# Two-layer diffusion trunk: order of the attention units, lag of the masked values, and the engine of the grouped mask

### What does this kernel compute?

```python
# layer 0
o_a = from_blocks(lax.map(lambda qb: dense_attend(qb, k_all, v_all, scale_a), to_blocks(q_a)))          # A
o_b = neighbourhood_attention(q_b, k_b, na_heads(vn), kc_b, vc_b, idx, bias)                            # B
# layer 1, windowed heads                                                                                 C
valid = ((s_pos[:, None, :] >= 0) & (s_pos[:, None, :] < s)
         & (jnp.abs(t[:, :, None] - s_pos[:, None, :]) <= GQA_WINDOW))
s_band = jnp.where(valid, s_band, -jnp.inf)
p = jax.nn.softmax(jnp.concatenate([s_band, s_ctx, s_sink], axis=-1), axis=-1).astype(v.dtype)
# layer 1, differential heads                                                                             D
p = jax.nn.softmax(s, axis=-1)
w = (p[:, :, 0] - lam * p[:, :, 1]).astype(v.dtype)
return jnp.einsum('bhqk,bkhe->bqhe', w, v)
# both layers
o = jnp.concatenate([o_long, o_short], axis=-1) @ p['w_out']
x = x + g1 * o
x = x + g2 * swiglu(modulate(x, norm2), w_gate, w_up, w_down)
```

### What does the change do?

Three things are done. The units of a short stream no longer follow those of the long one: its two context units come first, and its masked units are spread between the long stream's 18. The first pair of layer 0 keeps the old order, and the last pair of layer 1 has the two context units, then the long stream, then the masked units. The values of a masked unit come LA + 1 = 4 steps after its scores in layer 0 and 5 steps after in layer 1, not LA, and so two values can fall into one step. The triangle multiplies of kind C are issued on VectorE. The steps at which a stream's accumulator is read, the queries are loaded and the bias tables are built follow the new order.

```diff
@@ class AttPlan
-                    us = stream_units(kind, ci)
-                    self.first[s] = len(self.units)
-                    for i, u in enumerate(us):
-                        self.units.append((s, i == 0, i == len(us) - 1, *u))
+                ua, ub = [[(s - 1 + k, i == 0, i == n - 1, *u) for i, u in enumerate(us)] for k, us, n in
+                          [(k, us, len(us)) for k, us in enumerate([stream_units(x, ci) for x in (('A', 'B') if l == 0 else ('D', 'C'))])]]
+                if (self.pos.get(ci), h) == (0, 0):
+                    self.units += ua + ub
+                elif l == 1 and (ci, h) == (ords[-1], 7):
+                    self.units += ub[:2] + ua + ub[2:]
+                else:
+                    self.units += ub[:2]
+                    rest = ub[2:]
+                    for i, u in enumerate(ua):
+                        self.units.append(u)
+                        k = (i + 1) * (len(rest) + 1) // (len(ua) + 1)
+                        while len(ub) - 2 - len(rest) < k:
+                            self.units.append(rest.pop(0))
+                    self.units += rest
...
+        self.vat, self.vstep, before = {}, {}, {}
+        for g, u in enumerate(self.units):
+            kind = self.streams[u[0]][0]
+            st = max(g + ((LA + 1 if l == 0 else 5) if u[4] else LA), before.get(kind, 0) + (1 if u[1] else 0))
+            assert st < g + 6
+            before[kind] = st
+            self.vat.setdefault(st, []).append(g)
+            self.vstep[g] = st
+        self.done = {s: self.vstep[g] for s, g in self.last.items()}
...
-        g += 2 if l == 0 else 5
+        g += 2 if l == 0 else 6
...
-            g = self.last[s] + LA
+            g = self.done[s]
             self.fin1.setdefault(g, []).append(s)
             if kind != 'D' and h % 2 == 1:
-                self.fin2.setdefault(g + 2, []).append(s)
+                after = [self.done[x] for x in range(s + 1, len(self.streams)) if self.streams[x][0] == kind][:1]
+                self.fin2.setdefault(min([g + 2] + [max(x - 1, g) for x in after]), []).append(s)
...
@@ pe, att_stage
-                if 0 <= g - LA < G:
-                    values(g - LA)
+                for v in A.vat.get(g, []):
+                    values(v)
@@ dve, att_stage
+                    if tabs and kind == 'C':
+                        free(e, g % NS, (l, 'u', g))
+                        for off, w, m in tabs:
+                            p = PT[l][g % 6][:, off:off + w]
+                            ins = TT(p, p, MAT[f'tri{m}'], ALU.mult)
+                        ins.then_inc(PMC.h, PMC.up((l, g)))
@@ pool, att_stage
-                if l == 1 and g < G:
-                    s, first, last, pcs, tabs, width = A.units[g]
-                    if tabs:
-                        free(e, g % NS, (l, 'u', g))
-                        for off, w, m in tabs:
-                            p = PT[l][g % 6][:, off:off + w]
-                            ins = e.tensor_tensor(p, p, MAT[f'tri{m}'], ALU.mult)
-                        ins.then_inc(PMC.h, PMC.up((l, g)))
```

More of the change, by code:

```diff
@@ L270, in __init__ @@
         self.last = {u[0]: g for g, u in enumerate(self.units) if u[2]}
+        self.first = {u[0]: g for g, u in enumerate(self.units) if u[1]}
+        self.vat, self.vstep, before = {}, {}, {}
[7 more added lines that the diff above has]
+        self.done = {s: self.vstep[g] for s, g in self.last.items()}
         self.jobs, self.at = [], {}
@@ L301, in __init__ @@
                 if kind == 'D' and h % 2 == 1:
-                    todo.append((self.last[s] + LA + 9, ('T', ci, h // 2), 0, 1))
+                    todo.append((self.done[s] + 9, ('T', ci, h // 2), 0, 1))
         nk = ('F', l, 0)
@@ L356, in __init__ @@
                 if kind == 'A' and self.pos[ci] == 0:
-                    self.EBAT[self.first[s] + 8] = h
-                    self.spq.setdefault(2 if h < 2 else self.first[s - 4] + 12, []).append(('lib', h))
+                    self.EBAT[self.first[s - 2 if h else s] + (14 if h else 8)] = h
+                    self.spq.setdefault(2 if h < 2 else self.first[s - 6 if h > 2 else 0] + (16 if h > 2 else 10), []).append(('lib', h))
         for s in range(len(self.streams)):
@@ L1410, in att_stage @@
                     if g in A.EBAT:
+                        hh, h = h, A.EBAT[g]
                         if h == 0:
@@ L1419, in att_stage @@
                         TT(EB[h % 2][:, 896:1472], ebf[:, 192:768], namt[:, 896:1472], ALU.mult).then_inc(EBM.h, EBM.up((h, 1)))
+                        h = hh
+                    if tabs and kind == 'C':
[4 more added lines that the diff above has]
+                        ins.then_inc(PMC.h, PMC.up((l, g)))
                     if tabs and kind == 'B':
@@ L1824, in load_q @@
                     p = [x for x in range(s) if A.streams[x][0] == 'B' and A.streams[x][1] < 4 and A.streams[x][2] % 2 == h % 2][-1]
-                    gl = [x for x in range(A.first[p], A.last[p] + 1) if A.units[x][4]][-1]
+                    gl = [x for x in range(A.first[p], A.last[p] + 1) if A.units[x][0] == p and A.units[x][4]][-1]
                     e.wait_ge(PM.h, PM[l, gl])
@@ L1840, in att_stage @@
             for g in range(A.END):
[L1841 to L1846, removed]
+                if g - 3 in A.EBAT:
+                    h = A.EBAT[g - 3]
+                    e.wait_ge(EBM.h, EBM[h, 1])
+                    e.dma_start(out=eb_d[h], in_=EB[h % 2]).then_inc(EBS[h % 2].h, EBS[h % 2].up(h))
                 for ev in A.spq.get(g, []):
```

### What did one profiled run look like?

The page is one execution under the profiler, slowest core; times in us unless marked ns, Lnnn a source line. Parts: engine busy times, 40 slices in busy tenths (PEclk is TensorE's granted clock), DMA queues, the critical chain, the costliest instruction groups (busy, mean ns, idle before and its releaser), DMA issues.

```text
span 2815.8 us, 47079 instructions; the slowest of 8 cores (2791.4 to 2815.8 us)
## 1 busy us (share of the span) xinstructions
PE 2327.9 (83%) x13072; PEld 1141.4 (41%) x13072; DVE 962.6 (34%) x1768; ACT 1333.5 (47%) x2547; POOL 603.3 (21%) x760
## 2 busy tenths in 40 slices
PE   0667748688888899999995777778888888999999
PEld 0222223244444347544442333445555443444444
DVE  2545423333334323232323776122222232323221
ACT  0555549789999411111112434777777771111110
POOL 5244311000010001101003663333233420110000
PEclk9988879899999999999997998899999889999999
DMA  8677679655447453531325331865445635423111
GB/s 142 137 142 136 110 117 137 116 123 110 103 120 183 144 173 100 132 107 38 99 74 144 94 94 42 101 74 89 87 90 81 110 88 172 146 60 90 53 53 53
DMA packets 292036, 299.98 MB, mean 107 GB/s; under 512 B 113424, under 2 KB 201616, under 8 KB 290832
## 3 DMA queue, kind: packets, MB, share of 16 engines
q1 hardware_dynamic: 146384, 220.63, 26.4%
q0 software_dynamic: 145408, 76.35, 22.3%
HBM read 316.20 MB, written 82.31 MB: 142 GB/s over the span
## 4 chain that ended last, share of the span: by engine, by line
PE 61%; issue 9%; ACT 9%; DVE 7%; DMA 6%; SPq 4%; POOL 3%; ACTq 0%; DVEq 0%; POOLq 0%
PE pb L1036 23%; PE pb L1056 11%; PE pb L945 6%; ACT arena L1172 6%; PE pb L910 4%; PE pb L906 4%; PE pb L832 4%; PE pb L938 4%; PE pb L962 2%; POOL arena L1661 2%; SPq L1766 1%; DMA arena<-qa_s 1%; DMA arena<-xT 1%; SPq L1756 1%; DMA xs<-arena 1%
## 5 line engine op out<-in xcount | busy, mean ns | idle before, releaser
L1172 ACT ACTIVATE arena<-pb 128x512 bf16<-128x512 f32 (+2 forms) x1568 | 803.0, 612 | 125.9 <-PE pb L910 64.5
L1036 PE MATMUL pb<-arena 128*128 128x512 bf16 (+1 forms) x3168 | 652.2, 369 | 2.5 <-DVE arena L754 2.3
L945 PE MATMUL pb<-arena 128*128 128x512 bf16 (+5 forms) x1136 | 377.2, 353 | 157.3 <-POOL arena L1661 89.4
L1036 PEld LDWEIGHTS pb<-arena 128*128 128x128 bf16 x3168 | 310.7, 98 | 341.8 <-issue 8.6
L1236 ACT ACTIVATE arena<-pb 128x512 bf16<-128x512 f32 (+1 forms) x198 | 113.5, 573 | 534.7 <-PE pb L1036 534.5
L704 POOL TENSOR_TENSOR arena<-arena 128x512 bf16<-128x512 f32 (+1 forms) x152 | 150.2, 993 | 929.4 <-PE pb L1036 577.1
L910 PE MATMUL pb<-arena 128*128 128x512 bf16 (+5 forms) x880 | 325.2, 382 | 11.6 <-DMA arena<-qb_s 9.3
L1056 PE MATMUL pb<-arena 128*128 128x512 bf16 (+1 forms) x1584 | 324.5, 367 | 5.9 <-DVE arena L1508 5.9
L832 PE MATMUL pb<-arena 128*128 128x512 bf16 (+1 forms) x936 | 245.7, 413 | 70.2 <-DVE arena L754 44.2
L1508 DVE TENSOR_TENSOR arena<-pb,arena 128x512 bf16<-128x512 f32 (+1 forms) x198 | 131.0, 662 | 493.0 <-PE pb L1036 472.1
L938 PE MATMUL pb<-arena 128*128 128x129 bf16 x2304 | 240.5, 230 | 17.0 <-ACT arena L1172 15.7
(11 more groups left out here) (124 smaller groups left out, 2134.1 us busy)
## 6 DMA issues: line engine op xcount, KB each, us to landing
arena<-xs SPq DMA_DIRECT2D x288, 256.0 KB, 3.2
arena<-l_ada_w POOLq DMA_DIRECT2D x48, 512.0 KB, 7.6
xs<-arena SPq DMA_DIRECT2D x96, 256.0 KB, 2.3
arena<-xT SPq DMA_DIRECT2D x88, 256.0 KB, 4.1
wg_s<-l_ffn_w_gate POOLq DMA_DIRECT2D x44, 256.0 KB, 6.8
wd_s<-l_ffn_w_down POOLq DMA_DIRECT2D x44, 256.0 KB, 6.6
arena<-wg_s SPq DMA_DIRECT2D x44, 256.0 KB, 4.6
arena<-wd_s SPq DMA_DIRECT2D x44, 256.0 KB, 10.1
```

What stands on the lines that cost most here:

```text
L945: ins = e.matmul(pb[bb][:, c0:c1], v, P[:, off:off + c1 - c0], start=(first and i == 0), stop=fin, skip_group_check=True)
L1036: ins = e.matmul(pb[b][:, 0:N], w[:, fs, c * 128:(c + 1) * 128], h[:, c, 0:N], start=(c == 0), stop=(c == 7))
L1172: e.activation(PT[l][g % 6][:, 0:width], pb[b][:, 0:width], AF.Exp, scale=SC[kind]).then_inc(FREE_A[b].h, FREE_A[b].up((l, 'u', g)))
```

### How fast was the old version?

| | |
|---|---|
| median of 3 runs | 2813.46 us (2808.73 to 2822.48) |
| the profiled execution | 2817.38 us; span of its slowest core 2815.8 us |
| spans of the eight cores | 2791.4 to 2815.8 us |
| mean granted TensorE clock of the cores | 0.936 to 0.943 |
| TensorE busy | 2327.9 us (83%) |
| ScalarE busy | 1333.5 us (47%) |
| VectorE busy | 962.6 us (34%) |
| GpSimd busy | 603.3 us (21%) |
| GpSimd, the triangle multiplies (L1661) | 240, 107.7 us busy, mean 476 ns |

### What did the forecast say?

Layer 1 was taken as bounded by ScalarE's work plus two remaining waits, 494 of 560 us, and layer 0 by a nearly full ScalarE. 2813 - 56 (layer 1) - 10 (layer 0) = 2747 us, range 2715 to 2785.

### What happened to the run time?

New time over old: 1.0149, so slower.

| | before | changed |
|---|---|---|
| median | 2814.99 us (4 runs, 2808.73 to 2822.48) | 2859.38 us (4 runs, the lowest 2853.31) |
| ratio | 1 | 1.0149, 95% interval 1.0114 to 1.0185 |
| the profiled execution | 2817.38 us, span 2815.8 us | 2858.16 us, span 2856.6 us |

The changed kernel is 1.5% slower. One of its four executions, of 3102 us, fell into the chip's slower state, in which some cores show a lower granted clock, and every ratio here is of the other, fast executions.

A forecast was written before the change was run, and what follows sets the result against it.

The forecast's parts named there:

- the price of the handover: Layer 1: TensorE waits for the accumulator between one short stream's last values and the next one's first; 10 us charged.
- a rise was thought possible: Layer 1: the granted clock of 0.90 may rise with a denser TensorE; nothing counted for it.
- A gain of 10 us: Layer 0's attention, some 500 us, multiply already on VectorE: a steadier mix wins back about 10 us.
- a steadier mix of units: Layer 0: the reason given for winning back about 10 us of some 500 us.
- 95.2 of 100 us busy: Layer 0, mid-stage: ScalarE's busy time, given as why little can be won back.
- The 89.4 us of TensorE's waits for GpSimd: Layer 1: masked units' values wait 89.4 us for GpSimd's multiplies; all taken as removed, though not all becomes time.
- 56 us: Layer 1's forecast gain: at most 66 of 560 us can go, with 10 us charged for accumulator waits.
- The cap: Layer 1: ScalarE's 429 us plus waits of 50 and 15 make 494 us, so at most 66 of 560 can go.
- The slower side: Both layers: masked multiplies queue on VectorE with accumulator evictions; 72 stalls of 1.5 us add 108 us, about 2832 us; chance 0.05.
- The queue blamed: VectorE, both layers: masked multiplies queue in order with accumulator evictions, possibly stalling TensorE 1.5 us per stream pair.
- TensorE's small present waits for ScalarE of 15.7 us: TensorE's waits on such steps before the change, 15.7 us, given as why the slower outcome was unlikely.
- The chance of 0.05: Whole kernel: the probability given to a slower result, against 0.88 for faster and 0.07 for within half a per cent.

### Why was the prediction wrong?

**The outcome and its main cause.** The forecast was 2747 us, 2.4% faster; the kernel took 2859 us, 1.5% slower than the 2815 us before. The cause is the new order of units: it leaves one step (the scores of one tile) between the last product of a short stream and the first product of the next, which go to the same accumulator bank, at 31 places in each layer. ScalarE and VectorE must read the bank in between, and TensorE waited for them 133.1 us (61.7 in layer 0, 71.4 in layer 1) for the logarithms and 18.1 us for the copies. With the order alone put back the kernel took 2771 us, 0.9818 of the time of the kernel before, run beside it. With the streams still interleaved but eight long units behind the last masked one, those waits for the logarithms fell to 11.9 us and the kernel took 2789 us, 0.9888. So neither the later values nor VectorE's multiplies made it slower, and of what the new order cost the handover is most. Interleaving itself, with the handover wide, still left the kernel 0.7% behind the old order, 17 us; waits at the long stream's own accumulator in layer 0, which is then turned over in three steps, are over 8 us of it, and the rest stays open.

**The step that failed: the price of the handover.** The prediction saw that the short stream's last values would stand close ahead of the next short stream's first, and charged 10 us for it, in layer 1 alone. The runs have 77.6 us of waits there and 73.6 us in layer 0, which was charged nothing. Over the 31 tight handovers of layer 1 the charge is 0.3 us each, less than a read itself takes (0.59 to 0.68 us); measured were 2.5 us each. What counts is when the read starts. ScalarE and VectorE take their work in order, and ScalarE, the fuller engine, has its backlog in front: three exponentials, 1.57 us, in the layer 0 case, or the wait of 2.98 us for a chain of sums of squares plus two exponentials in layer 1. The mean wait for the logarithm was 61.7 / 27 = 2.3 us and 71.4 / 29 = 2.5 us. In layer 1 this mean is of two kinds: 14 waits behind an odd differential head, with its chain, took 3.9 to 4.1 us each, and the other 15 took 0.7 to 1.1 us. With the logarithm of the sums of squares three steps later in the changed kernel the wait fell to 14.3 us, but the wait for VectorE's copy, still behind the chain, rose from 6.2 to 42.9 us, and the kernel took 2846 us.

**What a stall costs beside its length.** Nothing was charged for the clock, and a rise was thought possible. After a stall of 2.1 us the granted clock went from 1.00 to 0.52 for a stretch of 3.5 us; 23 of the 30 stalls of 2 to 3.2 us in layer 0 were followed by such a fall, and over layer 0's attention it fell from 0.96 to 0.90. For the same 2431 matmuls TensorE was busy 469 us instead of 452.

**Layer 0.** A gain of 10 us was forecast. With the old order the later values alone made this stage 15.5 us shorter (17.9 by the medians of the eight cores), so the size was near for that part, by luck: the reason given was a steadier mix of units, and what shortened the stage with the mix as before was later values. TensorE's wait of 46.2 us for VectorE's multiplies by the bias tables, which the prediction did not count, fell to 18.6 us. The new order then took 63.3 us. ScalarE's 95.2 of 100 us busy had been read as a sign that little could be won. It also means that ScalarE has little time to spare for a read at short notice.

**Layer 1's gain.** The 89.4 us of TensorE's waits for GpSimd did vanish as forecast, and the lag alone did it: with the triangles left on GpSimd 2.6 us of them remained. But 56 us was too much for it. With the old order the stage became 31.9 us shorter, and with the new order 9.6 us. The cap was taken as ScalarE's work plus two of its waits, 494 of 560 us, and its waits for scores were thought to vanish with TensorE's. They did not: in the changed kernel they are 52.6 us where 43.9 had been. ScalarE makes part of them itself: where it stands 2.97 us for the chain of sums of squares in the trace of the kernel with the old order, TensorE runs out of score banks, stands 3.63 us, and restarts at 0.58 us a matmul instead of 0.38. With that logarithm issued three steps later the stage fell by another 34.6 us, to 503.2 us, the clock rose from 0.91 to 0.96, and the kernel took 2737 us.

**The slower side.** It was named with half of its mechanism, both accumulators turned over within a few steps in both layers, at 1.5 us for each of 72 pairs: 108 us, and 2832 us in all. The trace has 151 us of such waits in 63 waits, 2.4 us each. The queue blamed was VectorE's, masked multiplies ahead of the copies; only 18 of the 151 us are waits for VectorE's copy, and 133 are for ScalarE's logarithm. What spoke against it, TensorE's small present waits for ScalarE of 15.7 us, was no evidence. Those are waits of the differential heads' values for their exponentials and not for the read of an accumulator, and in the kernel before 18 long units lay between two short streams, so that a late read could not show. The chance of 0.05 was far too low.

**What stays open.** What the interleaving costs beside the handover in layer 0, and how much of the loss is the stalls' length and how much the clock behind them, is not separated by a run. A single wait of 22 to 24 us for a query load in layer 0 is in the slowest core of every kernel here, the one before too, and missing in some of the other cores, so it does not explain a difference between the kernels; no run was made for it.

### What carries over to other kernels?

When units are reordered, count for every accumulator the steps between its last write and its next first write, and compare their time with all that its readers have queued ahead of the read, not with the length of the read. A fuller reader makes a late one. A wait of TensorE is not worth its length: 89.4 us of them removed gave 32 us, and a wait of ScalarE that was 24 us shorter gave 35. So take the waits of every engine near its limit apart first, and ask which of them it causes itself.

### What did the runs show of the hardware?

A stall of TensorE of 2.1 us between busy stretches was followed by 3.5 us at a granted clock of 0.52, with score matmuls of 96x512 at 0.63 us instead of 0.38. Of 30 stalls of 1.99 to 3.18 us, all at a granted clock of 1.00 before, 23 were followed by a mean of 0.71 or less in the next 5 us and seven by 1.00; of 15 stalls of 3.9 us or more all were followed by 0.69 or less. In layer 1 with the old order the clock of the stage was 0.91 with stalls of TensorE of up to 4.4 us behind ScalarE, and 0.96 with these gone. VectorE's multiply of 128x128 bf16 took 219 ns in the median, GpSimd's 420 ns, and with the old order, once the values came five steps later, the kernel's time did not show the difference (2771 and 2780 us, inside the intervals of both). With the differential heads' logarithm moved back as well, VectorE's multiplies held TensorE for 33.9 us.
